# Key scores in fused passes, prompt attention with two heads in flight, the convolution on ScalarE and GpSimd, and the chunk inverse with turned transposes

### What is the reference?

```python
def ab_mixer(u, layer, past, w_in, w_out, ...):
    fq, fk, fv, ff, gconv, gz, ga, gb = jnp.split(u @ w_in, AB_SPLITS, axis=-1)
    if past is None:                                   # prompt, 512 tokens
        fo = fox_prompt(fq, fk, fv, logf)              # 4 heads of 128, blocks of 128 queries
    else:                                              # 8 samples, 16 pages of 128 keys each
        fo = fox_sample(fq, fk, fv, logf, k_cache, v_cache, lf_cache, layer, page_table)
    go, conv_new, S_new = gdn_mix(gconv, gz, ga, gb, conv_prev, S0, ...)
    return concat([fo, go]) @ w_out, ...

def fox_sample(...):
    s_past = einsum('bqhd,bkhd->bhqk', q, kp) * scale + ...   # the key scores
    p = softmax(concat([s_past, s_new])); return p @ v

def gdn_mix(...):
    c = silu(causal_conv(conv_in, conv_prev, conv_w))  # 4 taps, 1536 channels
    ...                                                # chunks: (I + A)^-1, A strictly lower triangular
```

### Which lines change?

- Key scores: for each of four pages and four heads one VectorE pass multiplies 128 columns of keys by the query and adds up the products (`accum_out`); the query is read from PSUM in the early batches. 28 batches instead of 24 lie in the projection, in buffers of three slots; four lie in prompt attention.
- Prompt attention: the heads use two sets of buffers, so the scores and exponentials of head h+1 lie between the turns and values of head h. Copies of K, V and the selector are gone.
- Convolution: ScalarE makes the scaled taps, GpSimd adds them; the samples' part is done at once on GpSimd.
- Inverse: the transpose of X is a turn of X by TensorE, copied by ScalarE, instead of a product and a subtraction; the last level computes only the corner block of 64.
- ScalarE takes up the samples' reads one level later. Loops of the projection and of attention are unrolled.

```diff
-        EARLY = 6
+        EARLY = 7
+        EARLY_UNITS = AB_CH - 4
+        def batches(n):
+            return range(KBATCH * EARLY * n // EARLY_UNITS, KBATCH * EARLY * (n + 1) // EARLY_UNITS)
...
-            def key_scores(place, slot, n, b, scores):
-
-                batch, of_slot, parity = n
+            def key_scores(place, slot, of_slot, b, scores):
+
                 landed = 16 * KBATCH
-                hold(dve, kpage_in[slot], landed * of_slot + landed, landed)
-                hold(dve, qbr_ready, b + 1)
-                hold(dve, sum_done, batch + 1)
-                dve.tensor_tensor(PROD[place][:, :, :], KPAGES[place][:, slot, :, :],
-                                  QBR[:, parity:parity + 1, :].broadcast_to([P, KBATCH, FOX_HEADS * P]), ALU.mult).then_inc(prod_done, 1)
-                hold(dve, prod_done, batch + 3)
-                dve.tensor_reduce(scores, PROD[place][:, :, :].rearrange("p g (h d) -> p g h d", h=FOX_HEADS),
-                                  AX, ALU.add).then_inc(sum_done, 1)
+                hold(dve, kpage_in[place][slot], landed * of_slot + landed, landed)
+                if place == 0:
+                    dve.wait_ge(qb_ready, b + 1)
+                    query = bank(Q_BANK[b % 2])
+                else:
+                    dve.wait_ge(qbr_ready, b - EARLY + 1)
+                    query = QBR[:, b % 2, :]
+                for g in range(KBATCH):
+                    for h in range(FOX_HEADS):
+                        page = KPAGES[place][:, slot, g, h * P:(h + 1) * P]
+                        ins = dve.scalar_tensor_tensor(out=page, in0=page, scalar=1.0, in1=query[:, h * P:(h + 1) * P],
+                                                       op0=ALU.mult, op1=ALU.mult, accum_out=scores(g, h))
+                ins.then_inc(prod_done, 1)
...
-            with dve.Fori(0, (AB_CH - 4) // 8) as i:
-                for m in range(8):
-                    take(8 * i + (m + 4), m)
...
+            for n in range(AB_CH - 4):
+                take(n + 4, n + 4)
+                for i in batches(n):
+                    key_scores(0, i % EARLY_SLOTS, i // EARLY_SLOTS, i // KBATCH,
+                               lambda g, h: SC[:, i // KBATCH, KBATCH * (i % KBATCH) + g, h:h + 1])
...
+            def convolve(c):
+                pool.wait_ge(cv_tap, c + 1)
+                for shift in range(1, CONV_W):
+                    if shift > 1:
+                        await_step(pool, cv_pool, f"add{shift - 1}", c)
+                    out = PRJ[:, AB_CONV + c, shift:SEQ]
+                    cv_pool.done(pool.tensor_tensor(out, out, CONV_TILES[c % 2][shift - 1][:, shift:SEQ], ALU.add), f"add{shift}")
...
+            def conv_taps(c):
+                source = PRJ[:, AB_CONV + c, :]
...
+                for shift in range(1, CONV_W):
+                    tap = PAR_CONV + CONV_CH * (CONV_W - 1 - shift) + c
+                    ins = act.activation(CONV_TILES[c % 2][shift - 1][:, shift:SEQ], source[:, 0:SEQ - shift], ACT.Copy, scale=PAR[:, tap:tap + 1])
+                ins.then_inc(cv_shifted, 1)
+                act.wait_ge(cv_shifted, c + 1)
+                tap = PAR_CONV + CONV_CH * (CONV_W - 1) + c
+                act.activation(source[:, 0:SEQ], source[:, 0:SEQ], ACT.Copy, scale=PAR[:, tap:tap + 1]).then_inc(cv_tap, 1)
...
+            for h in range(FOX_HEADS):
+                if h + 1 < FOX_HEADS:
+                    fox_tokens(h + 1)
                 for q in range(NBLK):
-                    score(q)
-                for q in range(NBLK):
-                    turn(q)
-                    values(q)
...
+                    fox_turn(h, q)
+                    if h + 1 < FOX_HEADS:
+                        score(h + 1, q)
+                    fox_values(h, q)
...
-                normalize(0)
-                normalize(1)
-                convolve(0)
-                normalize(2)
-                normalize(3)
-                keys(0)
-                convolve(1)
-                keys(1)
-                convolve(2)
...
+                later = h + 1 < FOX_HEADS
+                if later:
+                    fox_value_tokens(h + 1)
...
+                keys(h)
...
-                    if n < LEVELS - 1:
-                        gl_pe.done(per_head(bank_of(q, 1), lambda h: XIT[q][:, h, :], lambda h: T1[q][:, h, :]), f"x{n}{q}")
-                    gl_pe.done(per_head(bank_of(q, 2), lambda h: T1[q][:, h, :], lambda h: XIT[q][:, h, :]), f"xt{n}{q}")
...
+                    gl_pe.done(per_head(bank_of(q, 1), lambda h: XIT[q][:, h, :], lambda h: T1[q][:, h, :]), f"x{n}{q}")
+
+                def level_turn(n, q):
+                    await_step(pe, gl_dve, f"x{n}{q}", p)
+                    for h in range(GDN_HEADS):
+                        ins = pe.transpose(bank(bank_of(q, 2))[:, h * P:(h + 1) * P], XI[q][:, h, :], IDENT[:, :])
+                    gl_pe.done(ins, f"xt{n}{q}")
+
+                def corner_t(q):
+                    for h in range(GDN_HEADS):
+                        ins = pe.matmul(bank(bank_of(q, 0))[HB:P, h * HB:(h + 1) * HB], AT[q][0:HB, h, HB:P], XI[q][0:HB, h, 0:HB],
+                                        start=True, stop=True)
+                    gl_pe.done(ins, f"t{LEVELS - 1}{q}")
...
+                    for q in range(2):
+                        level_turn(n, q)
+                        if n + 1 < LEVELS - 1:
+                            level_t(n + 1, q)
+                        else:
+                            corner_t(q)
+                corner_xt(0)
+                values()
+                corner_xt(1)
+                values()
...
-                    if p == 0 and n in (3, 4):
-                        sample_read(n - 3)
-                    if p == 0 and n == 5:
+                    if p == 0 and n in (4, 5):
+                        sample_read(n - 4)
+                    if p == 0 and n == LEVELS - 1:
                         sample_gates()
```

More of the change, by code:

```diff
@@ L291, in trunk_program @@
         cursor["fp"] = cursor["fs"] = cursor["gd"] = cursor["abwork"]
[L292 to L295, removed]
+        QS = [new(f"QS{n}", [P, SEQ], area="fp") for n in range(2)]
+        KT1, VT1 = (new(n, [P, NBLK, P], area="fp") for n in ("KT1", "VT1"))
+        KT, VT = ([t[:, 0:SEQ].rearrange("p (n d) -> p n d", n=NBLK), t1] for t, t1 in ((TA, KT1[:, :, :]), (TB, VT1[:, :, :])))
+        prob_at = cursor["proj"] - 2 * 4 * KD * TOK + 4 * FOX_HEADS * TOK
+        PROB = [new("PROB0", [P, NBLK, SEQ], area="fp"), at("PROB1", [P, NBLK, SEQ], prob_at)]
         PTR = new("PTR", [P, 2, NBLK, P], area="fp")
-        STAT = new("STAT", [P, NBLK, 4], area="fp")
+        STAT = [new(f"STAT{n}", [P, NBLK, 4], area="fp") for n in range(2)]
+        CSUM, CTAP = (new(n, [P, CONV_CH, DEC], area="fp") for n in ("CSUM", "CTAP"))
         SCORE_BANK = (0, 1, 7, 5)
@@ L328, in trunk_program @@
         gate_pe = Steps(sem("gate_pe"), ["rt"])
[L329 to L337, removed]
+        fa_pe = Steps(sem("fa_pe"), ["ktok", "vtok"] + [f"score{q}" for q in range(NBLK)])
+        fb_pe = Steps(sem("fb_pe"), [f"{w}{q}" for q in range(NBLK) for w in ("turn", "pv")])
+        fa_act = Steps(sem("fa_act"), ["q", "ktok"] + [f"exp{q}" for q in range(NBLK)])
+        fb_act = Steps(sem("fb_act"), [f"pt{q}" for q in range(NBLK)] + ["hi"])
+        fa_dve = Steps(sem("fa_dve"), ["vtok"] + [f"{w}{q}" for q in range(NBLK) for w in ("max", "neg")])
+        fb_dve = Steps(sem("fb_dve"), [f"{w}{q}" for q in range(NBLK) for w in ("rinv", "norm")] + ["lo"])
+        fk_stored = [sem(f"fk_stored{n}") for n in range(2)]
+        fv_stored = [sem(f"fv_stored{n}") for n in range(2)]
+        kpage_in = [[sem(f"kpage0_in{n}") for n in range(EARLY_SLOTS)], [sem(f"kpage1_in{n}") for n in range(LATE_SLOTS)]]
         vpage_in = [sem(f"vpage_in{m}") for m in range(V_SLOTS)]
@@ L406, in trunk_program @@
         gp_act = Steps(sem("gp_act"), ["prev", "tail0", "tail1", "tail2"])
-        cv_dve = Steps(sem("cv_dve"), ["z", "p3", "s0", "p2", "s1", "p1", "s2", "w3"])
+        cv_tap = sem("cv_tap")
+        cv_shifted = sem("cv_shifted")
+        cv_pool = Steps(sem("cv_pool"), ["add1", "add2", "add3"])
+        cs_pool = Steps(sem("cs_pool"), ["m0", "m1", "a1", "m2", "a2", "m3", "a3"])
+        CONV_TILES = ((SQ, SSQ, TH), [at(f"TAP{n}", [P, SEQ], mo_at + 4 * (KD + FOX_HEADS) * TOK + 4 * SEQ * n) for n in range(3)])
         cv_act = sem("cv_act")
@@ L419, in trunk_program @@
                        + [f"{w}{q}" for q in both for w in ("kbe", "kde")] + [f"vb{q}" for q in both]
-                       + [f"t{n}{q}" for n in range(1, LEVELS) for q in both]
+                       + ["t10", "t11"] + [f"{w}{n + m}{q}" for n in range(1, LEVELS - 1) for q in both for w, m in (("xt", 0), ("t", 1))]
                        + [f"{w}{q}" for q in both for w in ("u", "wt")] + [f"o{q}" for q in both])
@@ L423, in trunk_program @@
```

(191 more changed lines are left out.)

153 lines of the change are left out of this document (58 added, 95 removed).

### What did one profiled run look like?

One profiled execution on the slowest core, in us unless ns is written; L12 is line 12 of the kernel. 1 busy time (PEld: TensorE's weight loads), 2 busy tenths in 40 slices (PEclk: granted clock), 3 DMA queues, 4 the chain that ended last, 5 costly groups with the idle time before them and its releaser, 6 DMA issues.

```text
span 2683.5 us, 53449 instructions
## 1 busy us (share of the span) xinstructions
PE 2533.7 (94%) x20127; PEld 2425.6 (90%) x20127; DVE 1373.5 (51%) x1381; ACT 542.4 (20%) x806; POOL 1679.7 (63%) x711
## 2 busy tenths in 40 slices
PE   7999998996588989999999999999999989999997
PEld 7999997994366779999999999999998889999997
DVE  4444336997853365444344444356676653444433
ACT  3222101003332212222012221012322221222101
POOL 5777775980010257777777777775564547777773
PEclk9999999997689989999999999999999999999998
DMA  4333334873346632333233233323333333333331
GB/s 123 89 92 97 98 74 116 249 225 97 105 130 189 193 94 87 94 89 103 86 107 94 86 94 96 97 74 122 97 113 114 97 104 87 93 89 91 101 86 64
DMA packets 472370, 290.97 MB, mean 108 GB/s; under 512 B 32785, under 2 KB 438411, under 8 KB 472270
## 3 DMA queue, kind: packets, MB, share of 16 engines
q1 hardware_dynamic: 411894, 229.54, 29.5%
q10 hardware_dynamic: 60384, 60.15, 7.5%
HBM read 273.50 MB, written 16.23 MB: 108 GB/s over the span
## 4 chain that ended last, share of the span: by engine, by line
PE 76%; DVE 9%; issue 5%; POOL 3%; DMA 2%; ACT 2%; ACTq 1%; DVEq 1%; SPq 0%; POOLq 0%
PE ACC L758 66%; PE ACC L973 3%; POOL WLO L696 2%; DMA RAW<-in_ab_w_in 1%; POOL WHI L693 1%; PE ACC L990 1%; DVE TB L2156 1%; DVE PROD L1711 1%; DMA SSR<-in_state_ret_S 1%; DVE SSR L2073 1%; PE ACC L966 1%; PE ACC L1202 0%; DVE XL L1613 0%; PE ACC L1212 0%; PE ACC L1236 0%
## 5 line engine op out<-in xcount | busy, mean ns | idle before, releaser
L693 POOL TENSOR_TENSOR WHI<-RAW,ZERO 128x1024 fp32r<-128x1024 f32 (+1 forms) x341 | 693.8, 2035 | 636.9 <-PE ACC L758 593.3
L696 POOL TENSOR_TENSOR WLO<-RAW,WHI 128x1024 fp32r<-128x1024 f32 (+1 forms) x341 | 956.1, 2804 | 48.1
L758 PE MATMUL ACC<-XH,WHI 128*128 128x260 f32 x4032 | 823.5, 285 | 10.0 <-POOL WLO L696 5.8
L758 PE MATMUL ACC<-XH,WLO 128*128 128x260 f32 x4032 | 813.8, 284 | 0.0
L758 PE MATMUL ACC<-XL,WHI 128*128 128x260 f32 x4032 | 812.5, 283 | 0.0
L758 PEld LDWEIGHTS ACC<-XH,WHI 128*128 128x128 f32 x4032 | 624.7, 189 | 30.2 <-issue 17.6
L758 PEld LDWEIGHTS ACC<-XH,WLO 128*128 128x128 f32 x4032 | 622.9, 189 | 0.0
L758 PEld LDWEIGHTS ACC<-XL,WHI 128*128 128x128 f32 x4032 | 621.7, 189 | 0.0
L758 PE MATMUL ACC<-HH,WHI 128*128 128x260 f32 x1408 | 284.5, 283 | 1.1 <-POOL WLO L696 1.1
L758 PE MATMUL ACC<-HH,WLO 128*128 128x260 f32 x1408 | 283.4, 283 | 0.0
L758 PE MATMUL ACC<-HL,WHI 128*128 128x260 f32 x1408 | 282.8, 282 | 0.0
(11 more groups left out here) (395 smaller groups left out, 2537.4 us busy)
## 6 DMA issues: line engine op xcount, KB each, us to landing
RAW<-in_ffn_w_gu SPq DMA_DIRECT2D x176, 512.0 KB, 3.8
RAW<-in_ffn_w_down SPq DMA_DIRECT2D x64, 704.0 KB, 4.5
KPAGES<-in_cache_fox_k ACTq DMA_DIRECT2D x96, 256.0 KB, 3.1
RAW<-in_c_w_in SPq DMA_DIRECT2D x48, 512.0 KB, 3.9
VPAGES<-in_cache_fox_v SPq DMA_DIRECT2D x72, 256.0 KB, 3.1
RAW<-in_ab_w_in SPq DMA_DIRECT2D x28, 512.0 KB, 4.2
VPAGES<-in_cache_fox_v ACTq DMA_DIRECT2D x56, 256.0 KB, 3.0
KPAGES<-in_cache_fox_k SPq DMA_DIRECT2D x32, 256.0 KB, 2.8
```

The costliest lines, as they stand in the source:

```text
L693: pool.tensor_tensor(WHI[:, slot, 0:nk, :], RAW[:, slot, 0:nk, :], ZERO[:, :].broadcast_to([P, nk, P]), ALU.add).then_inc(hi_split, 1)
L696: pool.tensor_tensor(WLO[:, slot, 0:nk, :], RAW[:, slot, 0:nk, :], WHI[:, slot, 0:nk, :].bitcast(F32), ALU.subtract).then_inc(split, 1)
L758: ins = pe.matmul(ACC[acc][:, n, 0:HALF], w[:, slot, k, :], a[:, k0 + k, n * HALF:(n + 1) * HALF], start=first and opens, stop=final and c ...
```

### How long did it take before?

| | before |
|---|---|
| median of 3 runs | 2692.89 us (2690.4 to 2698.13) |
| profiled execution, its own time | 2685.75 us |
| its span | 2683.5 us |
| busy: PE, PEld, DVE | 94%, 90%, 51% |
| busy: ACT, POOL | 20%, 63% |
| PE's share of the chain that ended last | 76% |

### What was predicted before the run?

With the change, VectorE was to limit the projection and ScalarE attention. Key scores plus 17, attention minus 37 and the inverse minus 20 summed to minus 40 us, giving 2652 us, range 2618 to 2690.

### Did it help?

New time over old: 0.984, so faster.

The changed kernel takes 2650.57 us (median of four runs, 2646.07 to 2654.14); the kernel before takes 2692.7 us beside it. The ratio is 0.984, 95% interval 0.9818 to 0.9861: 42 us faster. The profiled execution took 2651.95 us with a span of 2650.1 us. The total came out as forecast, by luck: only one of its three terms did, and the errors of the other two cancelled.

The account below looks back on a forecast made before the run.

Parts of the forecast that it names:

- key scores plus 17: Projection: sixteen fused passes a batch, 5.4 us, make VectorE need 7.1 us a unit against 6.4: plus 13, longer tail plus 4.
- attention minus 37: Prompt attention: convolution and one of two key batches leave VectorE, ScalarE becomes the limit at about 14 us a head; 108 to 70.
- the inverse of the chunk pairs minus 20: Chunk pairs: turns for products win 11 us, the halved last level and reordered copies about 9 more: minus 20.
- bound of 6 us: Mixer's input projection: TensorE is busy 148 of 154 us, so at most 6 us can be won there.
- ScalarE's sum, 14 us a head: Prompt attention: twelve scaled copies of about 0.6 us a head raise ScalarE from 6.4 to about 14 us, the limit.
- 11 us on turns in place of products: Inverse in the chunk pairs: a turn for a product wins 0.55 us, twenty times, 11 us.
- 9 on the halved last level and the reordered copies: Chunk pairs: the halved last level and the reordered copies, which meet the first pair's waits, win about 9 us.
- strongest way to a slower end: Projection: each accumulator reading costs 0.19 us, VectorE needs 9.1 us a unit, about 65 us lost, about 2700 us; slower 0.08.

### Why the total came out right and two of its terms did not

The kernel became 42 us faster by three gains. The two chunk pairs won 23.1 us, about half of it by the order in which ScalarE takes up the samples' reads and half by turns (transpositions by TensorE) in place of products and a halved last level. Attention won 14.4 us. The projection won 8.9 us and lost 1.8 in its tail; the gain came because the query in PSUM freed GpSimd's splits of the weights from waiting for VectorE. The norms and the start of the output projection gave back 1.4 and 2.2.

The forecast was minus 40 us: key scores plus 17, attention minus 37, the inverse of the chunk pairs minus 20. The total agrees with the 42 us by luck: the first term was 24 us too high and the second 23 us too low, and these errors cancelled. Only the last term was understood.

1. **Key scores: the size of a pass was wrong, and so the sign.** The forecast added 0.26 us for a pass of 128 columns and 0.08 for reading the accumulator, 0.34 in all, and made VectorE the limit at 7.1 us a unit of the projection instead of 6.4. (Over 24 units that is 16.8 us; its sum has 13.) The reading does cost 0.08 us (36.6 us for 448), but it lies under the next pass; passes follow each other every 0.21 us, a batch of sixteen takes 3.35, and VectorE needs about 0.7 + 28/24 x 3.35 = 4.6 us a unit, for 28 batches in 24 units. TensorE sets the projection, at 147.6 us for the 24 units, and is busy all of it. The forecast's bound of 6 us on what could be won there was taken from the time that TensorE did not show as busy; 8.9 were won, since its busy time fell as well, from 150.6 to 147.5 us.

2. **What kept the passes short is where the query lies.** The forecast counted a pass with one operand in PSUM, but not that the operand's place decides whether VectorE and GpSimd wait for each other. With the query copied to SBUF by ScalarE, and nothing else changed but the waits for these copies, the kernel took 2696.4 us, as long as before the whole change: passes that met a split of GpSimd lasted up to 2478 ns, the median 283. With the query in PSUM none of the 448 early passes lasted over 284 ns, though GpSimd split weights all the while. In the kernel before, both operands of the wide product lay in SBUF, and the two engines did its work and the splits one after the other (start us, us):

```profile
455.42 1.89 POOL L693 TENSOR_TENSOR WHI<-RAW,ZERO 128x1024 fp32r<-128x1024 f32 x1 [14.12 <-PE ACC L758]
456.12 3.34 DVE L1711 TENSOR_TENSOR PROD<-KPAGES,QBR 128x2048 f32<-128x2048 f32 x1
457.46 4.28 POOL L696 TENSOR_TENSOR WLO<-RAW,WHI 128x1024 fp32r<-128x1024 f32 x1
```

The product ends 2.15 us after the first split (459.46 against 457.31), and the low-part split 2.28 us after the product (461.74). Over the units VectorE's product took 3.2 us and the low-part split 4.26; after, with the query in PSUM, the split takes 2.40, and GpSimd's splits, 6.15 us a unit before, take 4.3. The chain of the kernel before runs through them, that of the changed kernel through TensorE alone: that is the projection's gain. The Trainium skill, page "SBUF — State Buffer", section "SBUF: two separate sides", says that a VectorE operation with two SBUF inputs and a GpSimd operation that reads SBUF exclude each other for a whole instruction; the trace agrees: in attention, where both operands of a pass lie in SBUF, a pass that began 0.18 us into an add of GpSimd lasted 1.35 us and ended 0.14 us after the add.

3. **Attention: the sum of the busiest engine is not the length of a head.** The forecast took ScalarE's sum, 14 us a head, as the period, and 70 us for the stage instead of 108 (that is minus 38; its sum has 37). ScalarE's sum was right (39.9 us in 64, 13.3 a head), but a head took 21.2 us and the stage 93.7. The work goes from engine to engine in fixed order: score, maximum, exponential, turn, copy, values, and the same engines' other work stands between in program order. Without the convolution a head took about 15 us and the stage 67, with no engine full. So the convolution, though it has left VectorE, still costs 27 us of attention on ScalarE and GpSimd: the first two groups of ScalarE's scaled copies (the taps) stand ahead of the first head, the others between the copies of one block and the next, and GpSimd's adds stretch the key batch of a head from 3.5 to 6.7 us, since the late passes read both operands from SBUF. Moving the key batch out of attention altogether left heads of 18.3 and 19.5 us and a time of 2643.1; so that batch in series explains some 2 to 3 us a head, not the shortfall. How the 15 us divide between the waits was not tried, and neither was which of the changes won the 14.4 us: two heads in flight, the convolution's move, one key batch a head instead of two, the copies that are gone, the unrolled loops. TensorE's mean granted clock in attention (a mean between its two levels) rose as well, from 0.66 to 0.77 of full speed, and its busy time there fell from 64.0 to 54.4 us; what that was worth is not separated either.

4. **The pairs: right in size, though the order won more than was left for it.** The forecast put 11 us on turns in place of products and 9 on the halved last level and the reordered copies. With ScalarE's order alone changed in the kernel before, it took 2678.1 us against 2691.8 beside it, and its first pair 81.2 us instead of 92.4: 11.2 of the pairs' 23.1 are ScalarE taking up the samples' reads after the copies that TensorE's next products wait for, instead of ahead of the page loads and these copies. The other 12 are, by subtraction, the turns and the halved last level: a level of the second pair takes 6.74 us instead of 7.76, 0.51 for each of its two turns where the forecast had 0.55. Twenty turns make some 10 us of it, so the halved level won little and the order more than the forecast had left for it. A level before, in the chain:

```profile
890.41 3.83 PE ACC L973 x32
894.24 0.97 PE ACC L990 x8
895.21 1.98 PE ACC L973 x16
```

In the chain after, a turn (L1113) stands where a product (eight of these matmuls) was:

```profile
849.38 0.59 PE ACC L1113 x4
849.97 0.89 PE ACC L1028 x8
850.86 0.44 PE ACC L1113 x4
851.30 1.79 PE ACC L1028 x16
```

The forecast's strongest way to a slower end, a reading of the accumulator at 0.19 us that makes VectorE the projection's limit, did not come about. VectorE did become that limit when the query was put into SBUF, and it then took back all of the gain.

### What carries over to other kernels?

When VectorE and GpSimd work side by side, look where both operands of a VectorE operation lie before counting its time: one operand in PSUM made it free of the neighbour here, two in SBUF made it wait for whole instructions. The busiest engine's sum is a floor for a stage of short dependent steps, and its period must be read from the chain with every engine's other work put in its program order. An in-order engine that serves the critical path should take its long side jobs up after the copies that others wait for; that alone was worth about 14 us here (10 to 21 by its interval).

### What had not been expected of the hardware

The reading of VectorE's accumulator is an instruction of its own of 0.08 us and lies under the next pass; ScalarE's took 0.19 us. VectorE and GpSimd waited for each other by whole instructions, so the loss went to the engine whose neighbour's instructions were long. With wide products both lost (3.2 us against the 2.3 that the same product took where GpSimd was idle, and splits of 4.26 against 2.40). With passes of 0.28 us a split took 2.45 us and an add of GpSimd 1.39 to 1.41 instead of 1.27, while VectorE waited up to 2478 ns for one pass.
